# Filler products behind two norms, and a swap of PSUM bank pairs around a grouped product

### What is the reference?

```python
h = _rms(x, norm_g[i]) * (1.0 + sc) + sh            # norm two (i = 1); norm three opens the second block
v, g = jnp.split(h @ w_in, 2, axis=-1)              # pool: 8 tiles, 4 for v and 4 for the gate g
...
pooled = jnp.stack([_window_mean(vg[:, :, k], w) for k, w in enumerate(POOL_WINDOWS)], axis=2) - vg
y = jnp.einsum('blgc,gcd->blgd', pooled, w_grp).reshape(B, L, BRANCH) * scale   # the grouped product
return (y * jax.nn.silu(g)) @ w_out                 # pool's output: 4 tiles
...
x = x + gt * o
```

### What does the change do?

The output tiles 25 to 28 change their bank pair (`out_bank`), and so do the first and the last group of the grouped product (`GRP_OUT`). The first group then waits for the silu of tile 22, the last for that of tile 23; the wait for the rounding of tile 25 goes. Behind the sums of squares of norms two and three, TensorE runs four float32 products of 128 by 448 into `at_ps[:, 1]`, which nobody reads.

```diff
+        def out_bank(n):
+            return 1 - n % 2 if n >= N_POOL_OUT else n % 2
+        GRP_OUT = [ps[:, 0, m, :] for m in range(2)] + [at_ps[:, i, :] for i in range(4)] + [ps[:, 1, m, :] for m in range(2)]
...
+                bank = out_bank(n)
...
-                    three(ps[:, slot, m, :], w_hi[:, slot, k, c], ...
+                    three(ps[:, bank, m, :], w_hi[:, slot, k, c], ...
...
+            def keep_busy(times):
+                for _ in range(times):
+                    nc.tensor.matmul(at_ps[:, 1, 0:N_COLS], mean_m[:, :], cols[:, :], start=True, stop=True, skip_group_check=True)
...
                 last_stats(u)
+                keep_busy(4)
...
             for g in range(4):
                 pe.wait_ge(g_lo_ready, 2 * g + 2)
-                if g == 0:
-                    pe.wait_ge(w_hi_done, N_GRP + 2)
+                if g in (0, 3):
+                    pe.wait_ge(gs_ready, 7 if g == 0 else 8)
...
-                    out_ap = (ps[:, 1, m, :], at_ps[:, m, :], at_ps[:, 2 + m, :], ps[:, 0, m, :])[g]
+                    out_ap = GRP_OUT[2 * g + m]
...
-                        nc.vector.scalar_tensor_tensor(x_sb[:, k, :], ps[:, n % 2, m, :], ...
+                        nc.vector.scalar_tensor_tensor(x_sb[:, k, :], ps[:, out_bank(n), m, :], ...
...
-                src = (ps[:, 1, k % 2, :], at_ps[:, k % 2, :], at_ps[:, 2 + k % 2, :], ps[:, 0, k % 2, :])[k // 2]
+                src = GRP_OUT[k]
```

More of the change, by code:

```diff
@@ L593, in tile @@
                     inc = (tile_done if m else half_done) if finish and k == ks[-1] else None
-                    three(ps[:, slot, m, :], w_hi[:, slot, k, c], w_lo[:, slot, k, c], src_hi[:, k, :], src_lo[:, k, :],
+                    three(ps[:, bank, m, :], w_hi[:, slot, k, c], w_lo[:, slot, k, c], src_hi[:, k, :], src_lo[:, k, :],
                           first and k == ks[0], last and k == ks[-1], inc)
@@ L1572, in update_steps @@
                         c = mod_col(r, part, k)
-                        nc.vector.scalar_tensor_tensor(x_sb[:, k, :], ps[:, n % 2, m, :], mods[:, c:c + 1], x_sb[:, k, :],
+                        nc.vector.scalar_tensor_tensor(x_sb[:, k, :], ps[:, out_bank(n), m, :], mods[:, c:c + 1], x_sb[:, k, :],
                                                        ALU.mult, ALU.add).then_inc(x_updated, 1)
```

### What did one profiled run look like?

How to read it: one execution, slowest core, us unless ns; L and a number is a source line. 1 busy time by engine, 2 the same in 40 slices (tenths; PEclk the granted TensorE clock), 3 DMA queues, 4 the chain that set the end, 5 groups by cost and what they waited for, 6 DMA issues and landing times.

```text
span 889.3 us, 11079 instructions; the slowest of 8 cores (883.2 to 889.3 us)
## 1 busy us (share of the span) xinstructions
PE 825.2 (93%) x4682; PEld 599.4 (67%) x4682; DVE 473.9 (53%) x639; ACT 244.1 (27%) x355; POOL 43.3 (5%) x87
## 2 busy tenths in 40 slices
PE   4799999999989989998998999999999999989876
PEld 1566665565657768786885878888878876654443
DVE  1449999997966778945769452434243202110001
ACT  4233321311363243422424131332221022011001
POOL 0001010100000100010010000000000000000000
PEclk9899999999999999998998999999999999978886
DMA  9968364544114715485183887774646749999993
GB/s 245 318 203 255 125 215 136 170 142 139 51 48 145 233 48 174 149 266 169 48 262 116 282 286 258 235 250 160 209 143 223 228 152 319 342 348 345 326 342 132
DMA packets 33313, 183.11 MB, mean 206 GB/s; under 512 B 3696, under 2 KB 3952, under 8 KB 18032
## 3 DMA queue, kind: packets, MB, share of 16 engines
q1 hardware_dynamic: 21312, 139.15, 47.6%
q0 software_dynamic: 11520, 41.95, 14.9%
q10 hardware_dynamic: 432, 1.31, 0.4%
HBM read 182.13 MB, written 0.26 MB: 205 GB/s over the span
## 4 chain that ended last, share of the span: by engine, by line
PE 72%; DMA 14%; DVE 8%; ACT 3%; issue 2%; SPq 1%; DVEq 0%; ACTq 0%
PE ps L568 15%; PE ps L570 14%; PE ps L569 14%; DMA w_raw<-w_stream 11%; PE ps L881 10%; PE at_ps L774 5%; PE at_ps L644 3%; DMA y_sb<-mod_stream 2%; PE at_ps L1017 2%; DMA mod_chunk<-mod_stream 1%; DVE y_sb L1637 1%; PE at_ps L952 1%; DVE w_lo L1478 1%; DVE mod_acc L1553 1%; PE at_ps L940 1%
## 5 line engine op out<-in xcount | busy, mean ns | idle before, releaser
L568 PE MATMUL ps<-h_hi,w_hi 128*128 128x512 f32 x512 | 211.3, 413 | 14.6 <-DVE h_lo L1511 13.8
L569 PE MATMUL ps<-h_lo,w_hi 128*128 128x512 f32 x512 | 202.1, 395 | 0.0
L570 PE MATMUL ps<-h_hi,w_lo 128*128 128x512 f32 x512 | 202.1, 395 | 0.0
L568 PEld LDWEIGHTS ps<-h_hi,w_hi 128*128 128x128 f32 x512 | 97.7, 191 | 50.7 <-issue 32.3
L1637 DVE SCALAR_TENSOR_TENSOR y_sb<-ypad,cols,y_sb 128x512 f32<-128x512 f32 x192 | 128.2, 745 | 0.0
L570 PEld LDWEIGHTS ps<-h_hi,w_lo 128*128 128x128 f32 x512 | 97.6, 191 | 21.5
L569 PEld LDWEIGHTS ps<-h_lo,w_hi 128*128 128x128 f32 x512 | 97.9, 191 | 20.3 <-issue 1.9
L881 PE MATMUL ps<-w_raw,h_own 128*64 128x256 f32 x736 | 94.3, 411 | 8.6 <-DMA w_raw<-w_stream 6.5
L881 PEld LDWEIGHTS ps<-w_raw,h_own 128*64 128x64 f32 x736 | 55.2, 146 | 41.5 <-DMA w_raw<-w_stream 8.7
L1478 DVE TENSOR_TENSOR w_lo<-w_raw,w_hi 128x2048 fp32r<-128x2048 f32 x28 | 64.1, 2288 | 28.8 <-ACT w_hi L1113 28.7
L1341 ACT ACTIVATE y_copy<-ps 128x256 f32<-128x256 f32 x35 | 13.4, 384 | 202.5 <-PE ps L881 202.5
(11 more groups left out here) (222 smaller groups left out, 996.2 us busy)
## 6 DMA issues: line engine op xcount, KB each, us to landing
w_raw<-w_stream SPq DMA_DIRECT2D x119, 1024.0 KB, 11.4
mod_chunk<-mod_stream POOLq DMA_DIRECT2D x80, 512.0 KB, 5.9
y_sb<-mod_stream SPq DMA_DIRECT2D x8, 512.0 KB, 17.4
gs_sb<-mod_stream SPq DMA_DIRECT2D x8, 512.0 KB, 15.6
w_raw<-w_stream SPq DMA_DIRECT2D x6, 512.0 KB, 23.4
x_sb<-x_t SPq DMA_DIRECT2D x4, 512.0 KB, 8.6
rope<-rope_in ACTq DMA_DIRECT2D x1, 512.0 KB, 9.5
decay<-decay_in ACTq DMA_DIRECT2D x1, 512.0 KB, 10.3
```

The source lines that it names most:

```text
L568: nc.tensor.matmul(out_ap, a_hi, b_hi, start=start, stop=False, skip_group_check=True)
L569: nc.tensor.matmul(out_ap, a_hi, b_lo, start=False, stop=False, skip_group_check=True)
L570: last = nc.tensor.matmul(out_ap, a_lo, b_hi, start=False, stop=stop, skip_group_check=True)
```

### How long did it take before?

| | |
|---|---|
| time, median of 3 runs | 891.72 us (891.27 to 892.93) |
| profiled execution, its own time | 891.09 us |
| its span, slowest core | 889.3 us |
| TensorE busy (matmul) | 825.2 us, 93% of the span |
| VectorE, ScalarE busy | 473.9 and 244.1 us |
| waits of TensorE's `ps` products for `h_lo` of VectorE | 13.8 us in 5 waits |
| the same for `w_hi` of ScalarE | 3.4 us in 1 wait |
| a wait of 1.19 us at 263.7 us, and the clock from 263 to 265 us | 1.00 |
| a wait of 2.41 us at 267.8 us, and the clock from 268 to 272 us | 0.57 |
| chain of waits, 772 to 875 us | mostly loads of `w_raw` |

### What did the forecast say?

TensorE, 93% busy, was taken to bound the kernel where the change acts. Gains of 6.6, 1.8 and 2.4 us, 10.8 at most, less one microsecond, gave 882.0 us, range 878.5 to 887.0.

### What happened to the run time?

Change in run time: -1.0%.

The kernel takes 882.30 us after the change, median of 4 runs (881.51 to 882.91), beside 891.73 us before: a ratio of 0.9899 with a 95% interval of 0.9887 to 0.9912. The forecast was 882.0 us.

The account below looks back on a forecast made before the run.

Parts of the forecast that it names:

- three terms: Gains of 6.6 us at the grouped product, 1.8 us at norm two and 2.4 us at norm three, 10.8 at most.
- the microsecond that it took off for later loads: One microsecond off the sum, for update steps where VectorE waits for 512 KB loads and the end bound by weight loads.
- The grouped product: First group starts without the 3.36 us wait, at full clock; products end near 420.7 instead of 427.2, tile 25 6.6 us earlier.
- the next limit: VectorE at tile 25: rounding ends at 414.85, eight steps of about 1.4 us deliver the last block near 427 us.
- Norm two: Half clock behind the idle 4.22 us makes 8 products 0.2 us late, costing about 1.8 us.
- norm three: Clock of about 0.5 behind the idle 3.92 us slows 12 products, costing 2.4 us.
- The fillers: At the norms they take 3.1 to 3.4 us, fit into the idle time and leave about 1 us.
- The fear that later loads would take the gain back: At the update steps and the end bound by weight loads, later loads cost gain; one microsecond was taken off.

### Why was the prediction right?

The kernel went from 891.73 to 882.30 us, 9.4 less; 882.0 was forecast, as a sum of 10.8 us at most less one microsecond. The main cause is the grouped product of the pooling mixer. TensorE no longer waits there until ScalarE has rounded the weights of tile 25, and so it also stays at full clock: the stage from the end of the gate tiles to the first update by tile 25 fell from 29.66 to 23.74 us (median of the eight cores), by 5.92 us. The clock behind the two norms gives another 1.59 and 2.58 us. These three make 10.1 us; two later stages became 0.3 us longer each, which leaves 9.5.

That the forecast came within 0.3 us is in part luck. Its three terms were together 0.7 us too large, and the microsecond that it took off for later loads was 0.4 us more than the 0.6 that the stages show; the two misses nearly cancel.

- **The grouped product was forecast to give 6.6 us; it gave 5.92.** The argument was that the first group only needs a silu that is long done, that 48 products then run back to back at 0.23 us, and that VectorE is done in time. This held: the group began 0.57 us after the last work of the gate stage, the clock was 1.00 instead of 0.60, and tile 25 followed without a wait. The two halves of the gain were taken apart: with the old wait kept and filled with four unread products the stage took 27.07 us. So 3.33 us came from the wait and 2.59 us from the half clock behind it. What was mis-sized is when the group ends: it was forecast for 420.7 us on a core where the last work of the gate stage starts at 408.61, so 12.1 us behind that, and it came 12.54 us behind it (408.51 to 421.05). Products of another stage, which the forecast doesn't list, delay the second group: from the first of them to that group's start it is 0.59 us. The forecast was also read from the slowest core, whose stage took 29.89 us before the change, beside the median of 29.66.
- **VectorE was called the next limit, and it had more room than was said.** It was to deliver the last block near 427 us at 1.4 us for each of eight steps; its steps were 1.26 us apart (416.73, 417.98 and 419.24 us), and it ended near 425 us. Before the change its steps were 1.40 us apart, the time that TensorE takes for the six products of a block at 0.233 us each, so the 1.4 us were most likely TensorE's pace and not its own.
- **Norm two was forecast at 1.8 us and gave 1.59, norm three at 2.4 and gave 2.58.** The fillers took 3.17 us where 3.1 to 3.4 were forecast, and left 1.22 and 0.91 us of idle time; the clock behind them was 1.00. With the swap kept and the fillers left out, TensorE idled 4.23 us at norm two, products were 0.43 us apart from the fifth on, and the kernel took 885.74 us. With the fillers alone it took 886.33 us.
- **A page of the Trainium skill says the same of the clock.** The Trainium skill's page "TensorE: Matmul & The Clock Gate", section "Part 1: The HAM clock gate (the "warmup" mystery)", says that "the default state is throttled, and activity releases the throttle". The trace agrees: products that nobody reads kept the clock at 1.00 over waits behind which it had been 0.50 to 0.60.
- **The fear that later loads would take the gain back came true in small part at most.** One microsecond was taken off for it. The stage of the update steps, where VectorE waits for 512 KB loads, became 0.3 us longer (33.20 to 33.50; with the swap alone it took 34.10), and the stage from the picking of the own tokens to the end stayed at 395 us (394.88 to 395.15), though much of its last 100 us waits for weights. Both differences are smaller than those among the cores. What starts earlier there also ends earlier.
- **Whether the parts add up exactly is not shown.** The swap alone saved 5.8 us (891.51 to 885.74) and the fillers alone 5.2 (891.51 to 886.33), together 11.0, while both made 9.4. But by their 95% intervals the two savings are only known to lie from 3.5 to 7.9 and from 3.6 to 7.0 us, so the difference is not clear of noise. The stages show one thing that can make it: the length of the slow stretch behind a wait varies. With the fillers alone the grouped product's stage took 28.69 us, 0.97 less than the median before, and with the swap alone the norm-three stage took 18.52, 0.99 less, though neither was touched there. It varies in the same way among the cores of the kernel before, from 28.44 to 29.91 and from 18.54 to 19.69 us. With both parts these stretches are gone, and what had been saved on them can't be counted twice.

### What carries over to other kernels?

Price a wait of TensorE by two terms: the wait, and the slow products behind it; here they were 3.33 and, on the median core, 2.59 us. Where the wait can go, move what is waited for (another bank is enough); where it can't, as at a norm, products into a bank that nobody reads save the second term, if they end before the data come. Before you believe such a sum, check the engine that delivers to the products, and compare stages, each within one core, because here the cores of one execution were already up to 2.9 us apart at norm two.

### What was not expected of the hardware?

- The clock does not always fall within the wait. After the same wait of 3.36 us the first product took 0.77 us in the kernel before, but with the fillers alone the first four ran at full speed (0.39 to 0.48 us) and the next ones took 0.63. At norm two with the swap alone it was also four. This moved a stage by about 1 us, and not only from kernel to kernel: at this wait in the kernel before, one core had 6 slow products where the seven others had 12. What decides it is open.
- The mean granted clock of a core is no measure of its time. The profiled execution of the kernel before had 0.947 to 0.962 and took 891.09 us; another run of it had 0.975 to 0.981 and took 889.34, and others with 0.973 or more took 890 to 894. In the first, the clock was at 0.81 to 0.83 from 770 to 870 us, where TensorE waits for loads of weights, and after the change it was 1.00 from 790 to 870 us; the stage that holds this stretch kept its length (394.88 and 395.15 us).
- Four float32 products of 448 columns took 3.17 us and began 0.75 us apart; rounded ones of 512 columns began 0.23 us apart. Per column that is 3.7 times as long. The Trainium skill's page "FP8 and Floating Point Precision", section "TensorE Precision Notes", says that true float32 takes four passes through the array; the 3.7 comes near that.
